# Attention steps of two groups in six of the sixteen pairs of a sequence

**Trace summary.** How to read it: one execution, slowest core, us unless ns; L and a number is a source line. 1 busy time by engine, 2 the same in 40 slices (tenths; PEclk the granted TensorE clock), 3 DMA queues, 4 the chain that set the end, 5 groups by cost and what they waited for, 6 DMA issues and landing times.

```text
span 2163.8 us, 62029 instructions; the slowest of 8 cores (2139.5 to 2163.8 us)
## 1 busy us (share of the span) xinstructions
PE 2015.1 (93%) x21168; PEld 1177.3 (54%) x21168; DVE 990.5 (46%) x2224; ACT 1437.4 (66%) x1888; POOL 1331.7 (62%) x2158
## 2 busy tenths in 40 slices
PE   1499999999999999999999999999999999999976
PEld 0255555555555665565565555555556565655643
DVE  1456555555444443343346665555454444433411
ACT  0023455667778788888884455667677788888884
POOL 4244566666666776667675556666667667766653
PEclk9778899999999999999999999999999999999987
DMA  9933333433332332332234444443333232321102
GB/s 127 115 75 91 91 91 91 92 91 79 67 87 58 82 81 56 58 77 56 53 77 96 96 102 101 92 82 86 84 87 86 58 68 71 83 50 44 50 12 78
DMA packets 240491, 169.05 MB, mean 78 GB/s; under 512 B 201920, under 2 KB 210240, under 8 KB 240192
## 3 DMA queue, kind: packets, MB, share of 16 engines
q1 hardware_dynamic: 234432, 154.59, 31.3%
q0 software_dynamic: 5760, 10.50, 4.7%
HBM read 93.24 MB, written 33.55 MB: 59 GB/s over the span
## 4 chain that ended last, share of the span: by engine, by line
PE 86%; DMA 3%; issue 3%; DVE 3%; ACT 2%; POOL 2%; SPq 0%; DVEq 0%; POOLq 0%; ACTq 0%
PE pj L429 32%; PE pS L447 15%; PE pO L471 13%; PE pj L512 11%; PE pj L560 10%; PE pS L452 2%; DMA W<-w_in 2%; DMA xin<-x 1%; ACT PT L613 1%; POOL VS L866 1%; DVE QT L754 1%; PE pj L543 1%; PE pj L535 1%; PE pj L500 1%; PE pj L544 1%
## 5 line engine op out<-in xcount | busy, mean ns | idle before, releaser
L613 ACT ACTIVATE PT<-pS 128x1024 bf16<-128x1024 f32 (+1 forms) x1088 | 1069.8, 998 | 414.0 <-PE pS L447 322.8
L866 POOL TENSOR_TENSOR VS<-VA,w 128x260 bf16<-128x260 bf16 x1088 | 675.9, 641 | 236.8 <-PE pO L471 127.7
L429 PE MATMUL pj<-W,uT 128*128 128x512 bf16 x3072 | 777.5, 388 | 23.6 <-DVE W L671 15.4
L471 PEld LDWEIGHTS pO<-VS,PT 128*128 128x128 bf16 x8448 | 396.2, 98 | 232.0 <-issue 101.4
L471 PE MATMUL pO<-VS,PT 128*128 128x65 bf16 x8448 | 446.8, 194 | 33.3 <-ACT PT L613 13.4
L429 PEld LDWEIGHTS pj<-W,uT 128*128 128x128 bf16 x3072 | 263.8, 99 | 368.3 <-issue 166.6
L447 PE MATMUL pS<-QT,KT 64*128 64x256 bf16 (+1 forms) x4352 | 422.9, 273 | 0.0
L512 PE MATMUL pj<-uT,W 128*128 128x256 bf16 x2048 | 268.8, 278 | 20.7 <-DVE W L671 10.2
L560 PE MATMUL pj<-WO,mixT 128*128 128x512 bf16 x1024 | 265.0, 390 | 8.5 <-DMA mixT<-mixed 8.5
L512 PEld LDWEIGHTS pj<-uT,W 128*128 128x128 bf16 x2048 | 190.1, 99 | 71.1 <-issue 47.1
L641 DVE TENSOR_TENSOR t_cos<-pj,cst 128x512 f32<-128x512 f32 x128 | 88.2, 689 | 265.5 <-PE pj L429 246.0
(11 more groups left out here) (76 smaller groups left out, 1784.4 us busy)
## 6 DMA issues: line engine op xcount, KB each, us to landing
xin<-x SPq DMA_DIRECT2D x64, 512.0 KB, 5.0
xres<-x SPq DMA_DIRECT2D x64, 512.0 KB, 5.6
y<-o_sb SPq DMA_DIRECT2D x64, 512.0 KB, 3.8
W<-w_in POOLq DMA_DIRECT2D x24, 256.0 KB, 28.5
cst<-cossin SPq DMA_DIRECT2D x64, 64.0 KB, 4.2
W<-w_in POOLq DMA_DIRECT2D x8, 258.0 KB, 16.3
WO<-w_out POOLq DMA_DIRECT2D x8, 256.0 KB, 54.8
mixT<-mixed SPq DMA_TRANSPOSE x64, 3.1
```

The costliest lines, as they stand in the source:

```text
L429: m = e.matmul(pj[b][:, :], lhsT=uT[(g // 2) % 2][:, kc, (g % 2) * 128:(g % 2 + 1) * 128], rhs=W[:, kc, COL[stage]:COL[stage] + 512], star ...
L471: m = e.matmul(pO[:, o:o + 65], lhsT=PT[:, k % N_PT, hh, c0:c0 + 128], rhs=VS[:, k % N_VS, x, hh, :], start=(jj == 0 and x == 0 and r == 0 ...
L613: e.activation(out=PT[:, g % N_PT, :, 0:n], in_=pS[g % 2][:, :, 0:n], func=AF.Exp, scale=0.125).then_inc(pt_full, 1)
L866: e.tensor_tensor(out=VS[:, g % N_VS, :, :, :], in0=VA[:, 2 * jj:2 * jj + 2, 2 * hp:2 * hp + 2, :], in1=bcast_ap(w[:, 2 * jj, 2 * hp:2 * h ...
```

**Timings so far.**

| what | value |
|---|---|
| time, median of 3 runs | 2152.82 us (2151.47 to 2153.05) |
| the profiled execution | 2165.35 us, span of its slowest core 2163.8 us |
| TensorE (PE) busy | 2015.1 us, 93% of the span |
| ScalarE (ACT) busy | 1437.4 us, 66% |
| chain that ended last | PE 86%, DMA 3%, issue 3%, DVE 3%, ACT 2%, POOL 2% |
| busy in 240 to 300 us | PE 59.53, ACT 28.74 of 60 us; granted clock 0.92 |
| busy in 300 to 360 us | PE 58.20, ACT 32.99; clock 1.00 |
| busy in 420 to 480 us | PE 58.92, ACT 39.32; clock 1.00 |
| busy in 480 to 540 us | PE 58.78, ACT 42.26; clock 1.00 |
| busy in 600 to 700 us | PE 99.65, ACT 79.00 of 100 us; clock 1.00 |

**Computes.**

```python
def reference(x, pre_norm_gain, w_in, fox_forget_bias, w_out, post_norm_gain):   # x: (16, 4096, 1024)
        u = rms_norm(h, pre_norm_gain[layer])
        proj = jnp.einsum('bsd,de->bse', u, w_in[layer])                          # 1024 -> 4104
        fq, fk, fv, fz, ff, rq, rk, rv, rz = jnp.split(proj, split_points, axis=-1)
        f_logit = ff + fox_forget_bias[layer].astype(ff.dtype)
        fox = forgetting_attention(...)        # 8 heads of 64: softmax(q.k/8 + c[t] - c[s], s <= t) @ v, c = cumsum(log sigmoid(f_logit))
        fox = fox.reshape(b, s, FOX_WIDTH).astype(x.dtype) * jax.nn.silu(fz)
        ret = retention(...)                   # 4 heads of 128: rotary, chunkwise recurrent, group-normalised
        ret = ret.reshape(b, s, RET_WIDTH).astype(x.dtype) * jax.nn.silu(rz)
        mixed = jnp.concatenate([fox, ret], axis=-1)
        out = jnp.einsum('bse,ed->bsd', mixed, w_out[layer])
        h = h + rms_norm(out, post_norm_gain[layer])
```

**Change tried.** In pairs 2 to 7 of each sequence (`p % NP in DOUBLE`) a step takes up to two groups of one head pair; a head pair with an odd number of groups ends with a single one. A step now does the value matmuls of all groups up to two before its last one, then the score matmuls of its groups; ScalarE does the exponentials in the same order. Buffers and waits of a group stay. The plan makes VS ahead by the groups whose values are done, and an iteration whose first step is double starts with one early step in place of two. The list ORDER holds the same stages in a new order.

```diff
-VS_AHEAD = 2
+
+DOUBLE = (2, 3, 4, 5, 6, 7)
...
+        self.step = []
+        self.step_of_pair = []
+        for p in range(self.n_pairs):
+            self.step_of_pair.append(len(self.step))
+            width = 2 if p % self.NP in DOUBLE else 1
+            for hp in range(4):
+                lo = self.number(p, hp, 0)
+                hi = lo + p % self.NP + 1
+                while lo < hi:
+                    k1 = min(lo + width, hi)
+                    self.step.append((lo, k1))
+                    lo = k1
+        self.step_of_pair.append(len(self.step))
+        self.step += [(self.n, self.n + 1), (self.n + 1, self.n + 2)]
+
+        self.values = []
+        lo = 0
+        for k0, k1 in self.step:
+            self.values.append((lo, max(lo, k1 - 2)))
+            lo = max(lo, k1 - 2)
...
 ORDER = """
-wscale B 0 / ff B / gn cb / load_cs b / f_add B / rq a 0 / load c / rq a 1 / rot_q a / load_cs a / radd_q a / rot_k a /
-square c / fz ca 0 / fz ca 1 / tanh_f ca / gate_f ca / rk a 0 / rk a 1 / mt e / lf B / fz cb 0 / fz cb 1 / rstd c / radd_k a /
-gate_f cb / rv a 0 / tanh_f cb / wscale B 1 / rt a / rv a 1 / rz a 0 / rz a 1 / rvs a / tanh_r a / xn c / xt c / gate_r a /
-csum B / out0 e 0 / out0 e 1 / osq0 e / og0 e / cumsum B / out1 e 0 / out1 e 1 / osq1 e / og1 e / mt f / load d / sc a / Sd a /
-orstd e / wscale B 2 / fqk0 B 0 / kv a / st a / fqk0 B 1 / fqk0_out B / ro a / oret a / stb a / post e / rq b 0 / rq b 1 /
-out0 f 0 / out0 f 1 / rot_q b / radd_q b / store e / rk b 0 / rk b 1 / reload f / bn a / gr a / rot_k b / osq0 f / out1 f 0 /
-out1 f 1 / radd_k b / og0 f / rt b / osq1 f / gn a / og1 f / rv b 0 / rv b 1 / rvs b / rz b 0 / post f / rz b 1 / orstd f /
-rstd d / tanh_r b / gate_r b / fqk1 B 0 / square d / fqk1 B 1 / kv b / store f / fqk1_out B / reload e+ / sc b / Sd b / st b /
-fqk2 B 0 / wscale B 3 / fqk2 B 1 / xn d / fqk2_out B / xt d / ro b / oret b / stb b / fqk3 B 0 / fqk3 B 1 / bn b / gr b /
-fv a 0 / fv a 1 / fv_out a / fv b 0 / fv b 1 / fv_out b / fqk3_out B / wohalf B
+wscale B 0 / ff B / gn cb / load_cs b / f_add B / rq a 0 / load c / rq a 1 / rot_q a / load_cs a / rot_k a / square c /
+radd_q a / fz ca 0 / fz ca 1 / tanh_f ca / gate_f ca / rstd c / rk a 0 / rk a 1 / mt e / wscale B 1 / lf B / radd_k a /
+fz cb 0 / fz cb 1 / gate_f cb / rv a 0 / tanh_f cb / rt a / rv a 1 / rz a 0 / rz a 1 / rvs a / tanh_r a / xn c / xt c /
+gate_r a / csum B / out0 e 0 / out0 e 1 / osq0 e / og0 e / cumsum B / out1 e 0 / out1 e 1 / Sd a / osq1 e / mt f / load d /
+sc a / orstd e / og1 e / wscale B 2 / fqk0 B 0 / fqk0 B 1 / fqk0_out B / ro a / kv a / stb a / post e / oret a / rq b 0 /
+st a / rq b 1 / out0 f 0 / out0 f 1 / rot_q b / radd_q b / store e / bn a / reload f / osq0 f / rk b 0 / rk b 1 / out1 f 0 /
+gr a / radd_k b / out1 f 1 / og0 f / rv b 0 / rot_k b / rv b 1 / rt b / osq1 f / gn a / og1 f / rvs b / post f / orstd f /
+rz b 0 / rz b 1 / tanh_r b / gate_r b / fqk1 B 0 / rstd d / square d / kv b / reload e+ / fqk1 B 1 / fqk1_out B / sc b / Sd b /
+st b / fqk2 B 0 / wscale B 3 / store f / fqk2 B 1 / fqk2_out B / xn d / ro b / oret b / stb b / fqk3 B 0 / fqk3 B 1 / bn b /
+fv a 0 / xt d / gr b / fv a 1 / fv_out a / fv b 0 / fv b 1 / fv_out b / fqk3_out B / wohalf B
 """
...
+        k0, k1 = gr.step[s]
+        if p is not None and k0 == gr.first[p]:
             plan.append(("aw", p, 0))
             plan.append(("w", p, 0))
-        while clock["vs"] < last and clock["vs"] <= s + VS_AHEAD:
+        while clock["vs"] < last and clock["vs"] < gr.values[s][0] + N_VS:
             plan.append(("vs", clock["vs"], 0))
             clock["vs"] += 1
         plan.append(("att", s, 0))
-        if s >= 2 and gr.is_last(s - 2):
-            pp, hp, jj = gr.of[s - 2]
-            plan.append(("nrm", 4 * pp + hp, 0))
+        for k in range(*gr.values[s]):
+            if gr.is_last(k):
+                pp, hp, jj = gr.of[k]
+                plan.append(("nrm", 4 * pp + hp, 0))
 
     stages = iteration_stages()
     for it in range(TP + 4):
...
                     here.append((stage, it - 1, part))
             elif 0 <= tile[who] < 2 * TP:
                 here.append((stage, tile[who], part))
-        n = gr.first[C + 1] - gr.first[C] if C is not None else (2 if it == TP + 2 else 0)
+        n = gr.step_of_pair[C + 1] - gr.step_of_pair[C] if C is not None else (2 if it == TP + 2 else 0)
         total = sum(COST.get(x[0], 0.0) for x in here)
-        early = min(n, 2)
+        early = min(n, 1 if C is not None and gr.step[gr.step_of_pair[C]][1] > gr.first[C] + 1 else 2)
         rest = n - early
         spent, given = 0.0, 0
         for entry in here:
...
                         m = e.matmul(pj[b][:, h * 128:(h + 1) * 128], lhsT=rqkT[:, h, :], rhs=st_b[:, h, :], start=False, stop=True)
                     m.then_inc(pj_full[b], 1)
                 elif stage == "att":
-                    if g >= 2:
-                        values(g - 2)
-                    if g < gr.n:
-                        scores(g)
+                    for k in range(*gr.values[g]):
+                        values(k)
+                    for k in range(*gr.step[g]):
+                        if k < gr.n:
+                            scores(k)
                 elif stage in ("out0", "out1"):
                     half = int(stage[3])
                     b, n = ring[stage, g]
...
                         e.wait_ge(vs_full, gr.number(p - 1, 3, 0) + 1)
                     e.activation(out=VA[:, g % NT, :, 0:64], in_=bank[:, :].rearrange("p (h d) -> p h d", h=FOX_HEADS),
                                  func=AF.Copy).then_inc(pj_taken[b], 1)
-                elif stage == "att" and g < gr.n:
-                    e.wait_ge(s_full, g + 1)
-                    n = 384 if gr.is_last(g) else 512
-                    e.activation(out=PT[:, g % N_PT, :, 0:n], in_=pS[g % 2][:, :, 0:n], func=AF.Exp, scale=0.125).then_inc(pt_full, 1)
+                elif stage == "att":
+                    for k in range(*gr.step[g]):
+                        if k < gr.n:
+                            e.wait_ge(s_full, k + 1)
+                            n = 384 if gr.is_last(k) else 512
+                            e.activation(out=PT[:, k % N_PT, :, 0:n], in_=pS[k % 2][:, :, 0:n], func=AF.Exp, scale=0.125).then_inc(pt_full, 1)
                 elif stage in ("osq0", "osq1"):
                     half = int(stage[3])
                     if half == 0 and g > 0:
```

More of the change, by code:

```diff
@@ L134, in att_step @@
         last = gr.first[p + 1] if p is not None else gr.n
-        if p is not None and s == gr.first[p]:
+        k0, k1 = gr.step[s]
+        if p is not None and k0 == gr.first[p]:
             plan.append(("aw", p, 0))
             plan.append(("w", p, 0))
-        while clock["vs"] < last and clock["vs"] <= s + VS_AHEAD:
+        while clock["vs"] < last and clock["vs"] < gr.values[s][0] + N_VS:
             plan.append(("vs", clock["vs"], 0))
```

**Effect.** Run time went down by 1.4%.

The changed kernel takes 2124.76 us (median of 4 runs, 2118.86 to 2194.60), the kernel before 2152.14 us (4 runs, 2151.21 to 2153.05). The ratio is 0.9864 with a 95% interval of 0.9842 to 0.9885; the medians are 27.4 us apart, where 13.8 had been forecast (2139 us, range 2122 to 2157). A ratio is taken to the kernel before that ran beside the changed one.

What follows compares the result with a forecast made beforehand. TensorE was taken to bound the kernel where the change acts, busy 58.2 to 59.5 of every 60 us. 2152.8 - 19 (merged bursts) + 5 (waits for exponentials) = 2139 us, range 2122 to 2157 us.

Steps and rivals of the forecast that it cites:

- 120 steps merge: Six pairs: 72 steps of a sequence had 132 groups, so 60 bursts of each sequence merge into the one before.
- a fixed 0.16 us of TensorE: Value and score bursts on TensorE: fixed parts of 0.07 and 0.09 us go once per merged step, 19 us.
- 5 us back to ScalarE: Double steps: TensorE waits for two exponentials, 2.0 us of ScalarE, when other work does not hide them; 5 us lost.
- the path named: Second group's values need the previous step's exponential; an o_sb square or table load between, 0.6 to 1.3 us, delays TensorE.
- the list was changed mostly by a place or two: Order of the list of stages: moved mostly by a place or two, counted as nothing.
- the other side: Late ScalarE and new-list waits on ring banks give back 26 us and more, about 2160 us; slower by over 0.2%: 0.15.
- The 88 steps: Pairs 6 to 8: ScalarE late in most double steps, 88 of the 144 steps, 0.3 us each.

**Why the prediction was half right.**

**The main cause.** The change made the kernel 27.4 us faster (2152.14 to 2124.76 us) by two parts of like weight: merged steps, which spare TensorE changes between 64-row and 128-row matmuls, and the new order of the list, which spares it waits. With single steps the new list alone measured 2137.18 us, 15 us less. With the old list double steps alone measured 2140.14 us, 12 us less. In the six pairs of the second sequence whose steps became double, 325.47 us before, each makes the other worth more: the list took 4.0 us, the double steps 4.7, both together 12.3.

**What merging gives.** The prediction held that 120 steps merge and that each saves a fixed 0.16 us of TensorE, 19 us. The mechanism was right. A double step takes 1.14 us where two single ones took 1.36, and in the six pairs TensorE's busy time fell from 318.35 us (single steps, new list) to 306.99, and from 319.39 to 307.52 with the old list: 0.19 to 0.20 us for each of 60 merged steps, 22 to 24 us in both sequences. The small rise over 0.16 is the only error of this term. When the same two groups stayed in one step but their bursts alternated (values, scores, values, scores), the step took 1.35 us again, TensorE was busy for 318.29 us, and the kernel took 2138.84 us, like single steps with the same list. So the saving hangs on the change between the 64-row score matmuls and the 128-row ones, of which a merged step has two fewer, some 0.1 us each, and not on the projections being cut less often. Nor is it a price of every burst: 128-row projections in front of 128-row values took 0.216 us a matmul in a burst of twelve and 0.215 us in one of four. The Trainium skill says on the page "TensorEngine Tiling (Array Packing)", section "Key Properties", that changing the tiling mode drains TensorE. The 1.35 us with four such changes and 1.14 us with two agree with that, though the traces show only the time and no drain.

**What was taken for waits.** The prediction gave 5 us back to ScalarE, since the second group's values need the last exponential. That wait is small: 1.1 us in the six pairs of the second sequence after the change. TensorE's idle time there is 6.2 us, against 3.1 with the same list and single steps, so double steps do cost 3 us of idle time per sequence, 6 in all. That the size came out near is luck: the path named is about a third of it.

**The step that failed** is the sentence that the list was changed mostly by a place or two, and that nothing is counted for it. The list alone measured 15 us, about half of the result. With double steps in the old list TensorE's idle time in the six pairs rose from 6.1 to 13.3 us, and 5.2 us of the 13.3 was one stage, which had waited 1.4 us before: the key-value matmuls of retention waited up to 1.55 us for a bank of the ring, because ScalarE did two exponentials (1.94 us) ahead of the square of the output in that bank, and VectorE could empty it only behind the square. The prediction had named this mechanism for the other side, waits on the ring through a late ScalarE, but had put it on the new list; it is real in the old one, and the new list is what keeps it away. (The 88 steps that it counted for this are those of pairs 5 to 7 in the kernel's numbering, not 6 to 8.) Moving that one stage behind the second half of the q projection, in the old list, cut the wait from 5.2 to 0.3 us and the six pairs from 320.81 to 314.77 us; the whole change has 313.20. A place or two in the list was the difference between 4.7 and 10.7 us per sequence. That double steps with the old list took 2140.14 us, close to the 2139 forecast, is luck too: merging gave more than the 19 us counted, and the idle time took back some 14 us and not 5.

**The sum as it should have been**, from stages at full clock: merging some -22 us, idle time that double steps add +6, the list by itself -15 (some 9 in the six pairs, the rest in the other pairs): -31, against 31.2 measured from the first pair's start to the last one's on two such cores, and 27.4 in the medians of the slowest core; why these show less was not followed up.

**What stays open.** Which places of the list take some 2 us out of the later pairs of each sequence was not tried (from the start of pair 8 to that of pair 15 in the second sequence: 502.22 us before, 500.40 with the list alone). Moving the one stage does nothing there (502.27); it does take 1.7 us out of pairs 0 and 1 of the second sequence (90.59 to 88.85 us). Of the 2.7 us that the move gives single steps in the six pairs, 2.0 are idle time (6.1 to 4.1 us): the stage's own wait of 1.4 us, and waits of projections for the bank that VectorE empties into the queries, 1.0 us before and 0.3 after. The other 0.8 are less work of TensorE (319.39 to 318.61 us), and are not explained.

**What to carry to other kernels.**

Where an engine is busy all the time, look for fixed time at changes between kinds of instruction: the length of a burst of six and of eight shows it, and merging bursts takes it away without removing any work. But whoever groups work on one engine makes the engines behind it work in lumps, and everything queued behind a lump comes later: before grouping, follow each buffer of a ring to the engine that empties it, and place its next user one lump later. A list of stages that was tuned for one grain has to be placed anew for another, and it is neither neutral nor a side matter: time both parts alone.

**What the runs showed of the hardware.**

At a granted clock of 1.00 a change between 64-row and 128-row matmuls cost TensorE some 0.1 us, whether a projection or a burst of value matmuls stood on the other side: a step of two groups took 1.35 us with four changes and 1.14 us with two. A change between two kinds of 128-row matmuls cost nothing that can be seen: bursts of twelve and of four projection matmuls in front of values took 0.216 and 0.215 us a matmul.
